# A decoder layer on one core: one group of weight loads issued later, and conditioning results taken between the halves of VectorE's accumulation

### Which function is being tuned?

```python
cond = jax.nn.silu(c)
mod = cond @ ada_w[l] + ada_b[l]
sh1, sc1, g1, sh2, sc2, g2 = jnp.split(mod[:, None, :], N_MOD, axis=-1)
xm = x * (1 + sc1) + sh1
proj = xm @ w_in[l]                       # 2048 -> 9216 columns
q, k, v, z, gate_logits = jnp.split(proj, ...)
y_att = dilated_mixture(q, k, v, rel_bias)
y_sgu = spatial_gating(z, ...)
branches = jnp.einsum('bspw,pwd->bspd', jnp.stack([y_att, y_sgu], axis=2), w_branch[l])
mix = jnp.sum(gates * branches, axis=2) @ w_out[l]
x = layer_norm(DEEPNORM_ALPHA * x + g1 * mix, ln1_g[l], ln1_b[l])
hm = x * (1 + sc2) + sh2
f = grouped_moe(hm, ...)                  # 16 SwiGLU experts, 2 for each token
x = layer_norm(DEEPNORM_ALPHA * x + g2 * f, ln2_g[l], ln2_b[l])
```

### Which lines change?

SyncE issues `first_row(3)`, the last quarter (0.77 MB) of the rows of turn 0, behind the first halves of units 2 and 3 instead of ahead of them. VectorE takes the result of unit 2, 4 and 6 between its eighth and its ninth step on unit 3, 5 and 7, instead of behind the sixteenth.

```diff
--- before.py
+++ after.py
@@ -642,11 +642,11 @@
             first_row(1)
             first_condition(3)
             first_row(2)
-            first_row(3)
             x_part(1)
             sp.wait_ge(first_mm, 2)
             load_unit_half(RING, 0)
             load_unit_half(RING + 1, 0)
+            first_row(3)
             sp.wait_ge(ada_mm, 2)
             load_unit_half(RING, 1)
             load_unit_half(RING + 1, 1)
@@ -1940,8 +1940,11 @@
                                   ALU.mult, ALU.add).then_inc(xm_ready, 1)
             for a in range(2, ADA_FIRST):
                 if a + 1 in ADA_EARLY_DVE:
-                    ada_part(a + 1, range(KC))
-                ada_take(a)
+                    ada_part(a + 1, range(8))
+                    ada_take(a)
+                    ada_part(a + 1, range(8, KC))
+                else:
+                    ada_take(a)
 
             def att(s):
                 if s < H:
```

### Where does the old version spend its time?

The page is one execution under the profiler, slowest core; times in us unless marked ns, Lnnn a source line. Parts: engine busy times, 40 slices in busy tenths (PEclk is TensorE's granted clock), DMA queues, the critical chain, the costliest instruction groups (busy, mean ns, idle before and its releaser), DMA issues.

```text
span 1810.3 us, 22311 instructions
## 1 busy us (share of the span) xinstructions
PE 1690.8 (93%) x9430; PEld 997.9 (55%) x9430; DVE 607.6 (34%) x1081; ACT 185.9 (10%) x439; POOL 363.3 (20%) x161
## 2 busy tenths in 40 slices
PE   7799998999999999979989999989999989899986
PEld 6588787878888878653434343433434224334322
DVE  0543657787576243331120320121111111211114
ACT  0001013100001100140100010100101001001001
POOL 0016620177677767200000000000000000000000
PEclk9899999999999999989989999999999999999998
DMA  9997894577778654349977899989999999899995
GB/s 387 422 428 224 340 394 198 238 320 318 319 314 348 279 226 180 152 173 428 425 299 304 323 404 428 427 361 427 424 427 428 428 427 426 363 428 422 428 427 209
DMA packets 51028, 630.10 MB, mean 348 GB/s; under 512 B 5775, under 2 KB 8240, under 8 KB 11848
## 3 DMA queue, kind: packets, MB, share of 16 engines
q1 hardware_dynamic: 49768, 623.15, 83.0%
q10 hardware_dynamic: 1120, 5.00, 0.7%
HBM read 624.46 MB, written 3.67 MB: 347 GB/s over the span
## 4 chain that ended last, share of the span: by engine, by line
PE 73%; DMA 17%; DVE 6%; issue 2%; POOL 1%; SPq 1%; ACT 0%; DVEq 0%; ACTq 0%; POOLq 0%
PE bank L859 22%; PE bank L1397 21%; PE bank L871 10%; DMA ring<-in_w_up_gate 7%; PE bank L1159 7%; PE bank L1235 4%; PE bank L830 3%; DMA region_g<-in_w_up_gate 3%; PE bank L883 3%; DMA ring<-in_ada_w 2%; DMA ring<-in_w_down 2%; DMA region_g<-in_w_down 2%; DMA ring<-in_w_in 1%; DVE ada_rows L1913 1%; POOL ring L730 1%
## 5 line engine op out<-in xcount | busy, mean ns | idle before, releaser
L859 PE MATMUL bank<-ring,region_b 128*64 128x512 f32 x1792 | 407.3, 603 | 35.7 <-DMA ring<-in_w_up_gate 31.7
L730 POOL TENSOR_TENSOR ring<-ring 128x1024 f32<-128x1024 f32 x152 | 360.9, 2401 | 342.3 <-DMA ring<-in_w_in 238.0
L859 PEld LDWEIGHTS bank<-ring,region_b 128*64 128x64 f32 x1792 | 126.0, 138 | 287.9 <-issue 253.2
L871 PE MATMUL bank<-ring,region_f 128*64 128x512 f32 (+1 forms) x1312 | 225.6, 528 | 6.8 <-DMA ring<-in_w_down 6.8
L1397 PE MATMUL bank<-ring,region_a 128*128 128x256 f32 x768 | 172.8, 382 | 6.3 <-DVE region_c L2104 4.2
L1397 PE MATMUL bank<-ring,region_x 128*128 128x256 f32 x768 | 170.4, 379 | 0.9 <-issue 0.7
L1397 PEld LDWEIGHTS bank<-ring,region_a 128*128 128x128 f32 x768 | 146.3, 191 | 29.5 <-issue 8.8
L1397 PEld LDWEIGHTS bank<-ring,region_x 128*128 128x128 f32 x768 | 145.3, 190 | 21.1 <-issue 1.1
L871 PEld LDWEIGHTS bank<-ring,region_f 128*64 128x64 f32 (+1 forms) x1312 | 74.4, 128 | 140.6 <-issue 117.8
L2337 DVE TENSOR_TENSOR region_a<-bank,region_a 128x512 f32<-128x512 f32 x128 | 79.7, 684 | 198.5 <-PE bank L883 187.7
L1913 DVE SCALAR_TENSOR_TENSOR bank<-ring,condT,bank 128x512 f32<-128x512 f32 x190 | 143.4, 755 | 5.7
(11 more groups left out here) (232 smaller groups left out, 1305.5 us busy)
## 6 DMA issues: line engine op xcount, KB each, us to landing
ring<-in_w_up_gate SPq DMA_DIRECT2D x112, 2048.0 KB, 19.5
ring<-in_w_down SPq DMA_DIRECT2D x56, 2048.0 KB, 16.2
ring<-in_ada_w SPq DMA_DIRECT2D x44, 2048.0 KB, 11.9
ring<-in_w_in SPq DMA_DIRECT2D x31, 2048.0 KB, 14.1
region_g<-in_w_up_gate SPq DMA_DIRECT2D x16, 2048.0 KB, 18.2
ring<-in_w_branch SPq DMA_DIRECT2D x8, 2048.0 KB, 15.0
ring<-in_w_out SPq DMA_DIRECT2D x8, 2048.0 KB, 10.4
region_g<-in_w_down SPq DMA_DIRECT2D x8, 2048.0 KB, 23.7
```

What stands on the lines that cost most here:

```text
L730: ins = pool.tensor_tensor(quarter(s, *out)[:, k:k + 4, :], quarter(s, *in0)[:, k:k + 4, :], quarter(s, *in1)[:, k:k + 4, :], op)
L859: last = nc.tensor.matmul(bank_of(x, j)[n * c:n * c + n, 0:2 * m], tokens(x, 8 * half + k), w[:, k % 4, :, m * c:m * c + m], start=(half = ...
L871: last = nc.tensor.matmul(bank_of(x, q)[n * c:n * c + n, 0:m], hidT[x][:, k, :], w[:, k % 4, m * c:m * c + m], start=(k == 0), stop=(k == ...
```

### What were the times without the change?

| | |
|---|---|
| time, median of 3 (lowest to highest) | 1813.08 us (1812.14 to 1813.78) |
| profiled execution: time, span | 1812.14 us, 1810.3 us |
| TensorE matmul busy over the span | 93% |
| VectorE busy over the span | 34% |
| 45 to 66 us: TensorE busy, granted clock, DMA share | 10.29 of 21 us, 0.80, 1.01 |
| 66 to 98 us: the same | 31.20 of 32 us, 0.92, 1.01 |
| 98 to 130 us: the same | 31.20 of 32 us, 1.00, 1.01 |
| 190 to 230 us: the same | 37.50 of 40 us, 1.00, 0.80 |
| 64 matmuls of rows 1 (from 65.46 us), of rows 2 (from 95.57 us) | 16.96 us, 14.05 us |

### What did the forecast say?

In the first 125 us, DMA engines are full and TensorE waits for conditioning results, then its own matmuls. Waits of 1.5 + 3.1 + 3.1 = +7.7 us, -2.5 us, +1.3 us: net +6.5 us, 1819.5 us, range 1814.8 to 1825.0 us.

### Faster or slower?

Run time went up by 0.72%.

| | before | changed |
|---|---|---|
| time, median (lowest to highest) | 1813.43 us (1812.14 to 1814.75) | 1825.78 us (1824.39 to 1827.62) |
| ratio to before, 95% interval | | 1.0072 (1.0058 to 1.0084) |
| span of the profiled execution | 1810.3 us | 1824.0 us |
| 98 to 130 us: TensorE busy, granted clock | 31.20 of 32 us, 1.00 | 29.61 of 32 us, 0.89 |
| 190 to 230 us: the same | 37.50 of 40 us, 1.00 | 40.00 of 40 us, 1.00 |

The account below looks back on a forecast made before the run.

Parts of the forecast that it names:

- The sign: Whole kernel: slower, net +6.5 us; chances were slower 0.80, same 0.16, faster 0.04.
- the cause behind it: First 125 us: no work is added or removed; three waits move, +7.7 us in sum.
- A wait of 3.1 us each at the second and the third boundary: Second and third boundaries: VectorE stops after eight steps for TensorE's result, then TensorE waits for VectorE, +3.1 us each.
- +1.5 us at the first boundary, from the later load of the last rows: First boundary: first_row(3) lands later, unit 2's result reaches VectorE later, and its last eight steps end later, +1.5 us.
- 1.3 us added for the low clock: TensorE's new idle stretches: may bring the low clock, costing up to 2.9 us each; 1.3 us added.
- 2.5 us taken in between 190 and 230 us: 190 to 230 us: a later TensorE finds transfers landed that it idled behind before, -2.5 us.

### Why was the prediction right in its direction and wrong in its size?

The kernel took 1825.78 us; the forecast was 1819.5 us with a range up to 1825.0 us. The sign, and the cause behind it, were right. The loss was nearly twice the forecast. What lacked was the price of TensorE's waits beyond their own length: the low clock behind them, and a meeting of VectorE with GpSimd that the delay brought about.

In what follows, `ada_step(a)` is TensorE's short sum of conditioning unit a, the take is VectorE's 0.16 us instruction that reads its result, and rows 1, 2 and 3 are the 64 matmuls that TensorE can start behind the first, the second and the third boundary, each once VectorE has made their columns `xm`.

- **Main cause: the take placed in the middle of VectorE's unit. Shown.** VectorE works in order. It stops after eight steps until TensorE's `ada_step` of the unit before is done, and its other eight steps, 6.25 us, end after TensorE needs them. With this order on VectorE alone the kernel took 1824.91 us beside 1814.54 us before (ratio 1.0062); with the new order of the loads alone it took 1813.9 us (ratio 0.9997).
- **A wait of 3.1 us each at the second and the third boundary: right.** `ada_step(4)` to `ada_step(5)` grew from 4.35 to 7.46 us, and `ada_step(6)` to `ada_step(7)` from 4.35 to 7.45 us.
- **+1.5 us at the first boundary, from the later load of the last rows: size right, and the path as forecast in the changed kernel.** Rows 1 started 1.84 us later. TensorE did the moved rows at 46.84 us after 6.03 us of idle time at the low clock, and the result of unit 2 was taken at 58.25 us. The later load costs this only because the take stands ahead of the eight steps: with the loads alone, VectorE began those steps at the landing of their data. That it needs the later load isn't shown: with VectorE's order alone rows 1 started 1.65 us later than before, since in that execution TensorE's clock stayed low for longer than in the kernel before.
- **1.3 us added for the low clock: too small.** This is the first step that failed. The reasoning knew that the clock can fall in idle time, put up to 2.9 us on each new wait, and entered 1.3 us for both. Behind the second boundary's wait the 64 matmuls of rows 2 took 17.00 us instead of 14.05 us, at a mean granted clock of 0.89 between 98 and 130 us: part of the stretch was at 1.2 instead of 2.4 GHz. With the waits filled by useless matmuls they took 14.05 us, although the result they needed came no earlier. At the third boundary the same matmuls (rows 3) took 15.55 us instead of 14.05 us with GpSimd held back, 1.5 us more. That is 4.45 us against 1.3 us; 0.73 us came back in rows 1, which took 16.23 us instead of 16.96 us. In the changed kernel the granted clock was 0.50 from 100 to 105 us and 1.00 again from 106 us on, with TensorE busy all the time from 99.89 us. The Trainium skill, TensorE: Matmul & The Clock Gate, Part 1, says of the clock that "the default state is throttled, and activity releases the throttle"; these rows agree.
- **The meeting of VectorE and GpSimd: missing from the sum.** This is the second step that failed. The forecast moved TensorE's work in time and kept every duration. Ten microseconds later, the last four blocks of `xm` ran beside GpSimd's first two combinations, took 5.44 us instead of 1.38 us, and handed TensorE its columns one by one. With GpSimd held until the blocks were made they took 1.38 us, and the stretch from rows 3 to the work behind them was 2.44 us shorter. The clock was also low for 3.0 instead of 6.7 us of rows 3 there, so how the 3.94 us of the third boundary beyond its wait divide between the meeting and the clock stays open. The time of that kernel, 1824.13 us, does not by itself differ from the changed one beyond the intervals; that the meeting slows VectorE rests on the trace.
- **2.5 us taken in between 190 and 230 us: right.** It was 3.2 us. TensorE had idled there behind transfers (a wait of 1.61 us, one of 0.73 us), and was busy for all 40 us when it came later.

Up to 220 us the sum is 1.84 us (start of rows 1), 2.48 us (from there to rows 2), 6.16 us (to rows 3), 3.94 us (to the work behind them), and 3.23 us taken in: 11.19 us, beside 12.35 us between the medians and an interval of the ratio that allows 10.5 to 15.2 us. The profiled pair ends 13.7 us apart. The granted clock is 0.93 instead of 0.97 in 380 to 430 us, and 0.97 instead of 1.00 in 630 to 680 us. The remainder is not shown to come from the change, and executions differ by more than this behind the front: with the new order of the loads alone the profiled execution was 0.49 us ahead of the kernel before at the same place and ended 4.6 us behind it.

### What carries over to other kernels?

Where an engine serves two others in program order, don't put a short hand-over ahead of long work whose data is already there unless its input is ready by then: here VectorE idled 5.63 us for a 0.16 us instruction, ahead of eight steps of 6.25 us that had followed without a pause before, and TensorE then waited 2.94 us for those. Price a new wait on TensorE by the wait, plus what the matmuls behind it cost at the low clock (2.94 us of wait cost 2.95 us more at the second boundary); a few useless matmuls in the gap show how much of the loss hangs on it: with them the kernel took 1818.93 us, and the meeting with GpSimd was gone as well. And when a delay moves work in time, look at what runs on VectorE and GpSimd at the new time.

### What did the runs show of the hardware?

In the changed kernel TensorE waited 2.94 us, ran 1.05 us of very small matmuls (128x1) and idled another 0.80 us; the granted clock fell from 1.00 to 0.50 at about 99 us, and the 64 matmuls behind went from 14.05 to 17.00 us. With three matmuls of 32x512 in the wait (idle 0.25 us) it stayed at 1.00.

The same idle time doesn't always cost the same. Behind a wait of 4.64 us in the kernel before, the granted clock was back at 1.00 from 55 us on; behind one of 4.70 us at the same place, in the kernel with VectorE's new order alone, only from 57 us on, and the four matmuls there took 1.92 us instead of 1.13 us.

VectorE's `TENSOR_SCALAR` from SBUF to SBUF, 0.41 us alone, took up to 2.43 us while GpSimd's `TENSOR_TENSOR` of 2.4 us ran, about the length of one GpSimd instruction. All twelve of the group in the changed kernel (duration ns min/median/max, first and last start):

```profile
L1883 DVE TENSOR_SCALAR region_a<-region_a,modcol x12: 402/406/2433, 66.7 to 137.7; 128x256 f32<-128x256 f32 x12
```

`TENSOR_TENSOR` with both inputs in SBUF went from 1.22 to 3.25 us beside GpSimd, and then GpSimd lost time too (6.67 instead of 4.67 us for two). `SCALAR_TENSOR_TENSOR` with one input in a PSUM bank kept its pace beside GpSimd:

```profile
161.69 18.72 POOL L730 TENSOR_TENSOR ring<-ring 128x1024 f32<-128x1024 f32 x8 [24.04 <-PE bank L1397]
...
166.22 7.09 DVE L1913 SCALAR_TENSOR_TENSOR bank<-ring,condT,bank 128x512 f32<-128x512 f32 x9
```

Nine in 7.09 us is 0.79 us a piece, as in the same instruction's eight steps in 6.25 us from 91.74 us on, when GpSimd did nothing. The Trainium skill, SBUF — State Buffer, Who interferes with whom, says that VectorE and GpSimd share one pair of ports. A VectorE instruction in a two-port mode, which `tensor_scalar` can enter, takes the pair for its whole length or is blocked while GpSimd has it; one with two SBUF inputs contends with a GpSimd instruction that reads SBUF; one with at most one SBUF input, outside those modes, doesn't contend. The second and the third reading agree with it. The first agrees too if `TENSOR_SCALAR` ran in a two-port mode, which no run here shows.
